# A four-layer hybrid backbone on eight cores: rows in four groups of 32 tokens, phase-ordered convolution output, deeper load rings, and transform results laid out by frequency

## The diff under test

Within a tile a partition is now e * 32 + k for token 128 k + 32 e + q, so neighbours in the convolution lie 32 columns away, and the turned tile gets wrapped copies at both ends. The convolution's products stay in phase order, also for the gate and the projection; residual tiles are loaded and stored as 128 rows of 4 KB, each 32 rows (128 KB) from the next. Taps load as 32-bit values by SyncE into six buffers; ScalarE spreads one of the four groups. The context convolution and the next layer's modulation are interleaved with the chunks. GpSimd normalizes. The transform's folds write 64 adjacent values (real and imaginary parts of 32 frequencies) in one copy into two alternating buffers, three of four of them by ScalarE. Residual tiles have eight buffers, the products four; the next layer's input weight loads in two parts during the projection and two at the odd stage's start, whose first block takes its products in another order.

```diff
+    def phase_rows(src):
+        return src.rearrange("(k e q) d -> e k q d", e=4, q=NPH)
...
-    MOD_AT = [2, 5, 7]
+    MOD_AT = [6, 11, 16]
+    CC_AT = [4, 8, 12, 16]
...
-        b["CP"] = [A.alloc([128, 24, 32], BF16) for _ in range(3)]
+        b["CP"] = [A.alloc([128, 24, 32], F32) for _ in range(6)]
+        b["wst"] = A.view(A.off, [128, KC, D], BF16)[0]
...
-                        mm = pe.matmul(p[:, g * 128:(g + 1) * 128], Ut[k % 2][:, 4 * h + g, d:d + 128],
+                        mm = pe.matmul(p[:, g * 128:(g + 1) * 128], Ut[k % 2][:, 4 * h + g, 32 * d:32 * d + 128],
...
+            if k in CC_AT:
+                ctx_conv(CC_AT.index(k))
+            if k in MOD_AT:
+                pe_mod(nxt, MOD_AT.index(k), b["wst"], 7)
...
+                act.activation(TP[k % 2][:, :, 96:128], b["CP"][k % 6], AF.Identity,
+                               scale=mask4[:, 3:4]).then_inc(*tp_a.up(l, k))
...
+                act.copy(Ut[k % 2][:, :, 32:160], pt)
+                act.copy(Ut[k % 2][:, :, 1:32], pt[:, :, 96:127])
+                act.copy(Ut[k % 2][:, :, 160:191], pt[:, :, 1:32]).then_inc(*ut_set.up(l, k))
...
-                    o = b["mixA"][:, m, 0:L].rearrange("p (i q) -> p q i", q=NPH)[:, 4 * j:4 * j + 4, :]
...
+                dve.scalar_tensor_tensor(b["mixA"][:, m, t0:t0 + nt], bank(2 + m)[:, :nt], v4[:, m, 3:4], b["ga"][j % 2][:, m, :nt],
+                                         ALU.add, ALU.mult).then_inc(*pw_set.up(l, j, m))
...
         for j in range(NB):
+            if j + 2 < NB:
+                stats(j + 2)
             if j + 1 < NB:
-                stats(j + 1)
-                norm(j + 1)
+                recip(j + 1)
             gated(j)
...
+        diag(0)
+        diag(1)
+        pool_mod_load(nxt, 1, b["wst"])
         diag(2)
+        pool_mod_load(nxt, 2, b["wst"])
         diag(3)
+        def norm(j):
...
+                ins = pool.tensor_scalar(b["z"][j % 2][:, i, :], src, mv[:, i, 0:1], b["lr"][j % 3][:, i:i + 1],
+                                         ALU.subtract, ALU.mult)
...
+        for k in range(NCK):
...
+            sp.dma_start(out=b["CP"][k % 6], in_=LW[l]["toep"][k]).then_inc(*cp_in[k % 6].up(l, "tap", k))
...
-        o = b["AB"].rearrange("p r (k m) -> p r m k", m=128)
-        src = bank(x % 4).rearrange("p (s m r k) -> p s r m k", s=2, m=4, r=2)
-        base = 125 - 4 * mm_
-        yield copy(o[:, :, 4 * mm_:4 * mm_ + 4, :], src[:, 0])
...
+        o = b["AB"][x // 16 % 2][:, 4 * m:4 * m + 2 * d, :].rearrange("p (s k) c -> p s k c", s=2)[:, :, 0:4, :]
+        return copy(o, bank(x % 4).rearrange("p (s k c) -> p s k c", s=2, k=4))
...
+            AB = b["AB"][g % 2][:, 0:128, :].rearrange("p (e q) (r k) -> p r q e k", q=NPH, r=2)
...
+                pe.matmul(bank(4 + y % 4), b["CF"][:, g, :], AB[:, 0, 4 * k:4 * k + 4], start=True, stop=False)
...
+            if t in (8, 20):
+                pool_win_load(l + 1, b["WinO"], ODD_IN, (t - 8) // 12, (t - 8) // 12 + 1)
...
+            src = rows(x_d, ctx_d, t) if l == 0 else rows(xres[0:L, :], xres[L:T, :], t)
+            sp.dma_start(out=b["xt"][t % 8], in_=src).then_inc(*xt_in[t % 8].up(l, t))
...
+        pool_win_load(l, b["Win"], ODD_IN, 2)
```

More of the change, by code:

```diff
@@ L216, in emit @@
     w_out = [dsig("w_out%d" % i) for i in range(2)]
-    cp_in = [dsig("cp_in%d" % i) for i in range(3)]
+    xt_in = [dsig("ring_in%d" % i) for i in range(8)]
+    cp_in = xt_in[:6]
     pw_in = dsig("pw_in")
@@ L221, in emit @@
     ut_set = sig("ut_set")
-    tp_set = sig("tp_set")
+    tp_a = sig("tp_a")
+    tp_d = sig("tp_d")
     cv_mm = sig("cv_mm")
@@ L261, in emit @@
     xadd_set = sig("xadd_set")
-    xt_in = [dsig("xt_in%d" % i) for i in range(4)]
-    xt_out = [dsig("xt_out%d" % i) for i in range(4)]
+    xt_out = [dsig("xt_out%d" % i) for i in range(8)]
     x_out = [dsig("x_out%d" % i) for i in range(2)]
@@ L338, in win_parts, with pool_win_load @@
         return [(c0, min(1024, nin - c0)) for c0 in range(0, nin, 1024)]
-    def pool_win_load(l, Win, nin):
+    def pool_win_load(l, Win, nin, first=0, last=4):
         wsrc = LW[l]["win"].rearrange("(kc p) n -> p kc n", p=128)
         for i, (c0, n) in enumerate(win_parts(nin)):
-            pool.dma_start(out=Win[:, :, c0:c0 + n], in_=wsrc[:, :, c0:c0 + n]).then_inc(*win_in[i].up(l))
+            if first <= i < last:
+                pool.dma_start(out=Win[:, :, c0:c0 + n], in_=wsrc[:, :, c0:c0 + n]).then_inc(*win_in[i].up(l))
     def ntile(j):
@@ L716, in even_conv_bufs @@
         b["pwt"] = A.alloc([128, 4, 512], BF16)
-        b["wst"] = A.alloc([128, KC, D], BF16)
         for k, s in (("st", 24), ("mv", 8), ("sd", 4), ("lr", 4)):
-            b[k] = [A.alloc([128, s], F32) for _ in range(2)]
-        b["CP"] = [A.alloc([128, 24, 32], BF16) for _ in range(3)]
+            b[k] = [A.alloc([128, s], F32) for _ in range(3)]
+        b["CP"] = [A.alloc([128, 24, 32], F32) for _ in range(6)]
         b["cv32"] = A.alloc([128, 4, LC], F32)
+        b["wst"] = A.view(A.off, [128, KC, D], BF16)[0]
         for k in ("ga", "z", "u2"):
@@ L726, in even_conv_bufs @@
         b["TP"] = [A.alloc([128, 24, 128], BF16) for _ in range(2)]
-        b["Ut"] = [A.alloc([128, 8, 130], BF16) for _ in range(2)]
+        b["Ut"] = [A.alloc([128, 8, 192], BF16) for _ in range(2)]
         b["dg"] = [A.alloc([128, 31, 128], BF16) for _ in range(2)]
@@ L761, in ctx_conv @@
             pe.wait_ge(*dg_set.at(l, c))
-            if c >= 2:
-                pe.wait_ge(*cc_set.at(l, c - 2))
-            p = bank(6 + c % 2)
+            if c >= 1:
+                pe.wait_ge(*cc_set.at(l, c - 1))
+            p = bank(6)
             for k in range(31):
@@ L771, in ctx_turn @@
             pe.wait_ge(*cc_set.at(l, 3))
+            if i == 1:
+                pe.wait_ge(*mod_set.at(nxt, 2))
             p = bank(6 + i)
@@ L828, in act_even_conv @@
         act.wait_ge(*lvec_in.at(l, 1))
[L829 to L837, removed]
+        Ut, TP = b["Ut"], b["TP"]
+        for k in range(NCK + 1):
+            if k < NCK:
+                act.wait_ge(*cp_in[k % 6].at(l, "tap", k))
+                if k >= 2:
+                    act.wait_ge(*cv_mm.at(l, k - 2, 1))
+                act.activation(TP[k % 2][:, :, 96:128], b["CP"][k % 6], AF.Identity,
+                               scale=mask4[:, 3:4]).then_inc(*tp_a.up(l, k))
+                act.wait_ge(*ut_mm.at(l, k))
+                pt = bank(k % 2).bitcast(BF16).rearrange("p (g i) -> p g i", g=8)
+                act.copy(Ut[k % 2][:, :, 32:160], pt)
+                act.copy(Ut[k % 2][:, :, 1:32], pt[:, :, 96:127])
+                act.copy(Ut[k % 2][:, :, 160:191], pt[:, :, 1:32]).then_inc(*ut_set.up(l, k))
+            if k in CC_AT:
+                c = CC_AT.index(k)
+                act.wait_ge(*cc_mm.at(l, c))
+                act.activation(b["cv32"][:, c, :], bank(6)[:, :LC], AF.Identity, bias=v4[:, c, 0:1]).then_inc(*cc_set.up(l, c))
         for i in range(NTC):
@@ L859, in act_even_conv @@
         root(0)
+        root(1)
         for j in range(NB):
-            if j + 1 < NB:
-                root(j + 1)
+            if j + 2 < NB:
+                root(j + 2)
             silus(j)
@@ L875, in spread @@
         def spread(k):
-            dve.wait_ge(*cp_in[k % 3].at(l, k))
+            dve.wait_ge(*cp_in[k % 6].at(l, "tap", k))
             if k >= 2:
                 dve.wait_ge(*cv_mm.at(l, k - 2, 1))
-            for c in range(4):
-                ins = dve.tensor_scalar(TP[k % 2][:, :, c * 32:(c + 1) * 32], CP[k % 3], mask4[:, c:c + 1], None,
+            for c in range(3):
+                ins = dve.tensor_scalar(TP[k % 2][:, :, c * 32:(c + 1) * 32], CP[k % 6], mask4[:, c:c + 1], None,
                                         ALU.mult, ALU.bypass)
-            ins.then_inc(*tp_set.up(l, k))
+            ins.then_inc(*tp_d.up(l, k))
         def evict(k):
@@ L895, in dve_even_conv @@
                 evict(k - 1)
+            if k in MOD_AT:
+                dve_mod(nxt, MOD_AT.index(k), 7)
         def src(j, i):
@@ L915, in stats, with recip @@
             ins.then_inc(*mv_set.up(l, j))
-        def norm(j):
+        def recip(j):
             n_ = ntile(j)
-            mv = b["mv"][j % 2].rearrange("p (i s) -> p i s", s=2)
             dve.wait_ge(*sd_set.at(l, j))
[L921 to L929, removed]
+            if j >= 3:
+                dve.wait_ge(*z_set.at(l, j - 3))
+            dve.reciprocal(b["lr"][j % 3][:, :n_], b["sd"][j % 3][:, :n_]).then_inc(*lr_set.up(l, j))
         def gated(j):
@@ L937, in gated @@
                 dve.wait_ge(*pw_mm.at(l, j, m))
-                p, g = bank(2 + m)[:, :nt], b["ga"][j % 2][:, m, :nt]
-                if stx == 0:
-                    o = b["mixA"][:, m, 0:L].rearrange("p (i q) -> p q i", q=NPH)[:, 4 * j:4 * j + 4, :]
[L941 to L945, removed]
```

(174 more changed lines are left out.)

41 lines of the change are left out of this document (18 added, 23 removed).

## The computation

```python
def _fourier_mix(v, fw):
    vg = v.reshape(b, l, B_GROUPS, B_GROUP_DIM)
    f = jnp.fft.fftn(vg, axes=(1, 3), norm='ortho').real
    return jnp.einsum('blgd,gde->blge', f, fw).reshape(b, l, B_WIDTH)

def _even_mix(h, ...):                      # D_MODEL 1024, widths 512
    a_val, a_glu, a_gate, b_val, b_gate = _split(h @ w_in, ...)
    u = a_val * jax.nn.sigmoid(a_glu)
    u = jax.nn.silu(_layernorm(_dwconv(u, a_conv_w) + a_conv_b, a_ln_g, a_ln_b))   # 31 taps
    y_a = (u @ a_pw_w + a_pw_b) * jax.nn.silu(a_gate)
    y_b = _fourier_mix(b_val, b_fw) * jax.nn.silu(b_gate)
    return jnp.concatenate([y_a, y_b], axis=-1) @ w_out

# each layer: x = x + gate * mix(rmsnorm(x) * (1 + scale) + shift); shift, scale, gate from c
# odd layers: gated 3-tap convolution beside windowed attention (8 query, 2 key/value heads)
```

## Where the time went without the edit

| | |
|---|---|
| median of 3 runs (lowest, highest) | 4165.73 us (4158.23, 4470.47) |
| profiled execution: time, span of its slowest core | 4159.81 us, 4157.1 us |
| busy: PE, DVE, ACT, POOL | 73%, 49%, 40%, 19% |
| DMA | 424.26 MB, mean 102 GB/s |
| chain that ended last: PE, DVE, DMA, issue, ACT, POOL | 50%, 14%, 13%, 10%, 8%, 4% |

### One profiled run, no edit

The page is one execution under the profiler, slowest core; times in us unless marked ns, Lnnn a source line. Parts: engine busy times, 40 slices in busy tenths (PEclk is TensorE's granted clock), DMA queues, the critical chain, the costliest instruction groups (busy, mean ns, idle before and its releaser), DMA issues.

```text
span 4157.1 us, 62646 instructions; the slowest of 8 cores (4134.2 to 4157.1 us)
## 1 busy us (share of the span) xinstructions
PE 3013.9 (73%) x20752; PEld 1651.4 (40%) x20752; DVE 2048.2 (49%) x3110; ACT 1671.3 (40%) x2928; POOL 779.0 (19%) x915
## 2 busy tenths in 40 slices
PE   3999533576999977878779964347789996566664
PEld 1444422133444545454434443122344444344443
DVE  1443466923444356565434444674344445455554
ACT  2443123601444356464444422262044434555544
POOL 0000500043222211212200032002512221111121
PEclk9999766698999989999889986668999998889888
DMA  9321523096222154241532132326822224131111
GB/s 188 107 83 56 104 41 76 27 249 230 102 102 92 62 141 120 70 134 63 125 128 104 59 80 60 64 66 157 286 92 102 102 76 120 68 112 65 63 62 44
DMA packets 181635, 424.26 MB, mean 102 GB/s; under 512 B 49680, under 2 KB 77968, under 8 KB 178000
## 3 DMA queue, kind: packets, MB, share of 16 engines
q0 software_dynamic: 79664, 221.82, 20.2%
q1 hardware_dynamic: 101664, 198.45, 14.6%
HBM read 354.95 MB, written 131.07 MB: 117 GB/s over the span
## 4 chain that ended last, share of the span: by engine, by line
PE 50%; DVE 14%; DMA 13%; issue 10%; ACT 8%; POOL 4%; DVEq 0%; ACTq 0%; POOLq 0%; SPq 0%; another core or an unknown queue 0%
PE ps L463 23%; PE ps L471 7%; PE ps L1654 6%; DMA xres<-arena 5%; DVE arena L1771 3%; ACT arena L1716 3%; POOL arena L972 2%; DVE arena L945 2%; PE ps L1591 2%; PE ps L1578 2%; DVE arena L1123 2%; DMA arena<-toep 2%; PE ps L424 2%; DVE arena L409 2%; PE ps L803 1%
## 5 line engine op out<-in xcount | busy, mean ns | idle before, releaser
L463 PE MATMUL ps<-arena 128*128 128x512 bf16 (+1 forms) x4976 | 1053.1, 369 | 4.6 <-DVE arena L450 3.1
L463 PEld LDWEIGHTS ps<-arena 128*128 128x128 bf16 x4976 | 481.5, 98 | 519.5 <-issue 17.1
L1716 ACT ACTIVATE arena<-ps,arena 128x642 bf16<-128x642 f32 (+2 forms) x528 | 414.7, 786 | 328.3 <-DVE arena L1771 175.5
L1771 DVE TENSOR_REDUCE arena<-ps 128x1 f32<-128x642 f32 (+2 forms) x528 | 424.3, 805 | 207.9 <-PE ps L1581 199.1
L471 PE MATMUL ps<-arena 128*128 128x512 bf16 x1568 | 361.7, 384 | 16.0 <-DMA arena<-win 14.6
L1578 PE MATMUL ps<-mask_s,identb_s 128*128 128x384 bf16 (+1 forms) x512 | 173.1, 338 | 254.8 <-ACT arena L1716 229.6
L1880 POOL TENSOR_TENSOR arena<-arena 128x512 f32<-128x512 f32 x132 | 166.6, 1262 | 864.6 <-DVE arena L1829 864.6
L389 ACT ACTIVATE arena<-arena 128x1024 bf16<-128x1024 f32 x136 | 143.1, 1052 | 410.3 <-DMA arena<-xres 396.6
L1111 PE MATMUL ps<-arena 128*128 128x512 bf16 x1088 | 259.3, 400 | 46.8 <-DVE arena L1183 46.4
L635 DVE SCALAR_TENSOR_TENSOR arena<-arena,ps 128x512 bf16<-128x512 f32 x64 | 154.2, 2409 | 235.7 <-PE ps L471 235.7
L1591 PE MATMUL ps<-identb_s,arena 128*128 128x128 bf16 x2560 | 239.0, 225 | 17.5 <-DVE arena L1809 8.6
(11 more groups left out here) (158 smaller groups left out, 4701.7 us busy)
## 6 DMA issues: line engine op xcount, KB each, us to landing
arena<-xres SPq DMA_DIRECT2D x24, 2048.0 KB, 13.0
xres<-arena SPq DMA_DIRECT2D x68, 512.0 KB, 6.1
arena<-xres POOLq DMA_DIRECT2D x16, 2048.0 KB, 10.2
arena<-wmod POOLq DMA_DIRECT2D x12, 2048.0 KB, 21.9
arena<-win POOLq DMA_DIRECT2D x10, 2048.0 KB, 46.2
arena<-xres SPq DMA_DIRECT2D x34, 512.0 KB, 6.1
arena<-x SPq DMA_DIRECT2D x8, 2048.0 KB, 9.3
sA<-arena POOLq DMA_DIRECT2D x32, 512.0 KB, 4.5
```

The source lines that it names most:

```text
L463: mm = pe.matmul(p[:, :nt], Win[:, c, m * 128:(m + 1) * 128], h[:, c, :nt], start=c == 0, stop=c == KC - 1)
L1716: act.activation(b["p"][u % 3][:, :g.nk + 2], PS[:, r0:r0 + g.nk + 2], AF.Exp, bias=sq[:, 1, g.hh:g.hh + 1], scale=1.0, accum_out=sq[:, 2, ...
L1771: dve.reduce_max(sq[:, 1, g.hh:g.hh + 1], PS[:, g.wc0:g.wc0 + g.nk + 2], AX.X, negate=True).then_inc(*max_set.up(l, u))
```

## On the chip

The kernel now needs 7.6% more time.

The kernel after took 4492.22 us (median of 4 runs) against 4163.11 us before; the ratio is 1.0762, 95% interval 1.0658 to 1.0866. The ratio leaves out one run of each kernel, 4670.20 and 4470.47 us, that fell in the slower of the two states in which a kernel's runs come. The profiled execution took 4450.97 us.

The account below looks back on a forecast made before the run. Each even-layer stage was taken to wait for something other than arithmetic: tap loads, VectorE's gated writes, strided folds, projection transfers. Savings 38 + 48 + 60 + 30 - 5 = 171 us, twice 342, from 4166 gave 3824; predicted 3825, range 3745 to 3925.

Parts of the forecast that it names:

- deeper rings hide latency: about 140, 30 less: Even layers' output projection: moving about 40% of the weight load out and deeper rings bring 172 us to about 140.
- 30 less, of which 5 come back: Output projection 30 us less per even layer, with 5 us of it lost again at the odd stage's start.
- The way to the other side: Projection's residual rows at 128 KB stride make transfers about 2.5 times as long: some 340 us, total near 4220; slower: 0.02.
- Convolution loop: Even layers' convolution with context tail, up to the first pointwise result: some 155 us to 115 to 120, 35 to 40 less.
- Normalization: Even layers' normalization loop: cheaper gated writes and normalizing on GpSimd bring a block from 20.4 to about 14.5 us, 45 to 50 less.
- forecast chain of 14.5 us a block: Normalization loop, serial per block: statistics 3, table loads and root 3, SiLU 3, pointwise 4.5, last product 0.7 us.
- Transform: Even layers' transform: whole-bank copies of 0.67 us replace two strided folds of 1.67 us per bank; 120 us becomes about 60.
- compute terms of layer 0: Savings forecast per even layer for convolution loop, normalization and transform: 38, 48 and 60 us.
- 171 were forecast: Sum of savings per even layer: 38 convolution, 48 normalization, 60 transform, 30 projection, minus 5 at the odd stage's start.

## Review

### Why the prediction was wrong

**The main cause.** The residual and input tiles of the even layers were written as 4 outer by 32 inner steps, and a transfer ran on as many DMA engines as it had outer steps: with 4 outer steps the tiles moved at 105 GB/s with a quarter of the 16 engines busy, with 8 at 211 GB/s, with 16 at up to 421 with all of them busy. Changing the 4 to 16 alone took the kernel from 4492.22 to 3943.73 us; giving the projections of the kernel before four outer steps, each over 32 neighbouring rows, took it from about 4165 to 4581.15 us.

The Trainium skill, "DMA: Bandwidth & Descriptors", section "Why a DMA increments its semaphore by 16 and not by 1", says that the largest count up to 16 that divides the outermost (slowest) dimension of both sides is the number of engines used. The traces agree with that rule at the three counts that were run: queue shares of 25.5% at 4 and 45.9% at 8 outer steps, and at 16 a share of 75.3%, with the weight load's 20.0% beside it.

**The step that failed: "deeper rings hide latency: about 140, 30 less".** That is the term for the output projection, 172 us before. It took for granted that a transfer in the new row order still has all engines. The projection with the odd layer's start grew from 191.3 to 392.7 us in layer 0. A ring of eight tiles in place of four could hide nothing: the transfers were the limit, and SyncE was held 4.7 us for most issues. Even with 16 outer steps the stretch took 181.2 us, 10 less and not the 25 forecast (30 less, of which 5 come back), since the DMA engines then stay at 9 tenths; with 4.22 of the 7.08 MB of weights still in it, the stage stays bound by transfers.

**A loss that no term had: the input stages.** Their tiles have the same row order. Layer 0 got its first product at 119.0 us in place of 69.8 and lost 24 us more behind it. The chain of the kernel after (start, duration, what) shows the reload for layer 2 in its last line here:

```profile
483.67 31.36 DMA arena<-wmod
517.51 19.40 DMA arena<-wmod
...
2239.99 37.44 DMA arena<-xres
```

The same reload in the kernel before:

```profile
2078.79 8.95 DMA arena<-xres
```

With 16 outer steps the first product came at 78.8 us, the reload took 12.30 us, and the input stage behind the first product took 314.5 us, as before the change (315.4).

**The way to the other side was named, with another mechanism and a chance of 0.02.** The prediction put it at some 340 us a projection and 4220 us in all, if rows stored far apart made each tile's transfers 2.5 times as long. The stage did take 360 us, but that this number came close is luck: neighbouring rows in four groups were as slow (a share of 24.2%), and rows up to 2 MB apart in 16 groups used all engines. The total went beyond 4220 since the input stages lost as well. The Trainium skill, the same page, section "Latency and other measured facts", gives 164 GB/s at a row pitch of 2 MiB against 207 at 512 KiB, for copies of 16 KiB rows between tensors in HBM. No run here has that case; with 4 KB rows no such loss shows in the runs of this case: 35.66 MB / (146 x 0.753) = 324 GB/s per full share in the kernel with 16 outer steps, against 332 for the contiguous rows of the kernel before.

**Convolution loop, forecast 35 to 40 us less: 25 less.** The prediction gave the taps six buffers and another queue, and moved the modulation products into the loop. The tap loads no longer stop it, but the modulation weights do: the two waits of 31.4 and 19.4 us above are on the chain. That is read from the chain and was not tried. Normalizing on GpSimd has a small part in it: with that back on VectorE the stretch took 126.7 us in place of 131.9 (profiled runs, both with 16 outer steps).

**Normalization, forecast 45 to 50 us less: 22 less.** The gated writes fell to 0.75 us as forecast. The step that failed is that the normalizing could go to GpSimd at no cost to the loop: the forecast chain of 14.5 us a block (statistics, root, SiLU, pointwise, product) had no term for it. It costs 2.07 us an instruction there, four in a row, on the cycle that runs through statistics, normalizing, transpose on TensorE, pointwise and product, and a block took 19.0 us. With 16 outer steps and the normalizing back on VectorE (0.54 us each), the stretch fell from 133.6 to 105.5 us in layer 0 and the kernel from 3943.73 to 3880.49 us; from the 155.0 us before that makes 49 less, the size forecast.

**Transform, forecast 60 us less: 75 less.** Right in kind; one copy of 0.69 us for each bank and the reordered loop took it from 134.3 to 59.6 us. What of that is the copies and what the order was not separated.

The compute terms of layer 0 add up to 25 + 22 + 75 = 122 us less, forecast 146. They were real, and were covered by transfers that one number in an address pattern had cut to four engines: the projection's 201, the late start's 49 and the input stage's 24 us are 274 more.

With 16 outer steps and the normalizing on VectorE, the kernel's 3880.49 us lies inside the stated range of 3745 to 3925 us. The terms of layer 0 then came to 26 us less in the convolution loop, 49 in the normalization, 72 in the transform and 14 in the projection, 161 together where 171 were forecast; the sum is near partly because the transform gave more than its term and the convolution and the projection less.

### What to carry to other kernels

When a change rewrites the address pattern of a transfer, read its outermost step first: an outer count of 4 used a quarter of the DMA engines here, with scattered rows and with neighbouring ones, with eight buffers and with four. A DMA busy share that stands still at 2 or 5 tenths while everyone waits is the sign of it. The fix here was a step of 16 outermost (the kernel before had its 128 rows outermost and also filled the engines), and a deeper ring was none. Work moved to an engine that is mostly idle is free only if it doesn't stand in the loop's cycle.

### What the runs showed of the hardware that was not expected

- The rate of the tiles doubled with the outer count: 105 GB/s at 4 and 211 at 8, 26 GB/s an engine. At 16 it is no longer steady: but for the ends of the stage, the slices lie between 207 and 421 GB/s, the highest of them 26 GB/s for each of 16 engines.
- Transfers on four engines delay those of other queues. In the first stage the last part of the input weight, which GpSimd's queue loads, landed after 128.9 us in place of 57.6, and the 1 MB table F1, which stands in SyncE's queue with the tiles, after 98.2 in place of 31.6; the queues' total was 119 GB/s (first 160 us) in place of 192 (first 110 us). With 16 outer steps the two landed after 66.1 and 38.3 us.
- GpSimd needs 2.07 us for a tensor_scalar of 128x512 from f32 to bf16 with two per-partition scalars, VectorE 0.54 us.
- A backlog shows at the issuer: with 4 outer steps a load's issue took 0.55 us with four buffers and mostly 4.7 us with eight, at the same transfer rate; with 16 outer steps and eight buffers it took 0.55 us.
